# Expert indices of the middle groups beside the next group's first attention tile, attention one step deeper: an encoder block on one core

## The chip, the cores and the metric

One Trainium2 chip, one of its cores. The metric is the device time of one execution in microseconds (us); smaller is better.

## What is computed

One encoder layer over 1024 tokens of width 1024, everything in float32:

```
n  = RMSNorm(h);  z = n @ W_in            # A q|A k|A v|B q|B k|B v|gate A|gate B
A  = dense attention, 8 heads of 64, 2 key heads, q and k normed and rotated
B  = attention in a window of +-128 keys, with sink logit and relative bias
h += W_out( sigmoid(gA) * (A @ P_A) + sigmoid(gB) * (B @ P_B) )
xn = RMSNorm(h)
# experts: 8 heads, 128 x 128 product keys, top 16 each
s1, i1 = top_k(q1 @ keys1, 16);  s2, i2 = top_k(q2 @ keys2, 16)
top, ci = top_k(s1[:, None] + s2[None, :], 16)
e    = i1[ci // 16] * 128 + i2[ci % 16]    # the expert indices
gate = softmax(top)
h += sum over 8 x 16 of gate * gelu(xn . U[e]) * V[e]
y  = RMSNorm(h)
```

U and V are tables of 16384 rows of 4 KB in HBM. A token needs 128 rows of each.

## The kernel before

The 1024 tokens are 8 tiles of 128. They go through the front of the layer in four groups of 1, 2, 3 and 2 tiles (`SIZES`), called groups 0 to 3. The front of a group is, in this order: queries (`queries`: q products, norm and rotation, transposes); attention, all heads of the full kind for all tiles, then all of the windowed kind; gates and branch products (`gating`); the output product; the second RMSNorm; and `retrieve`, which makes product-key scores, picks the best keys (`top_keys`), pairs them (`top_pairs`), and at last works out the expert indices and gates of each tile (`experts_of`, lines 1497 to 1520, with two calls of `pick`).

Experts are done in two ways. The two tiles of group 3 use a dense stage at the end: 128 blocks of the tables pass through TensorE. The other six tiles (`SLOTTED`) gather rows. Their work is cut into 768 slots, 128 a tile. Slot m gathers one U row for each of 128 tokens (GpSimd, an indirect DMA into one of 5 buffers), takes the dot products (VectorE, L1573), gathers the V row of slot m - 22 (`LAG`), and adds it: on VectorE (L1594) or, for some rows, on TensorE (L1002), with a diagonal matrix that ScalarE makes, into two PSUM banks from which VectorE takes the sum later (L1602). Attention uses those banks for its transposes, so no row is added on TensorE there.

The slots of a tile can start when its indices stand. They are laid between the steps of the front of the next group and of the dense stage: `merge` runs one step of the front and then as many slots as `SLOTS` says for it. Every engine follows the same list, each with its own instructions in order. The list comes from `schedule`, which gives each step of `front_steps` (name, TensorE us, VectorE us, MB of weights) slots by a rule of costs, up to the number of slots whose indices are known by then:

```
upto = min(int(spent + 1e-6), SL * sum(SIZES[:i + 1]), total)
```

`SHARE` says what part of the rows placed in a kind of step is added on TensorE: all in "q" and "expert", 0.7 in "key" and "pair", 0.25 in "gate", none in attention ("scores a" is the full kind, "scores b" the windowed one) and none in the dense blocks.

A head of attention takes one step i in each engine's loop, of two halves between which slots may stand. TensorE makes scores(i), then transposes the probabilities of head i - 1, then multiplies those of head i - 2 by the values. VectorE takes the maximum (L1353, L1354), ScalarE the exponentials (L1102) and the copy of the transposes (L1116). Scores and probabilities have two buffers each.

The dense stage ("build", then "block") reads the tables through SyncE's queue. GpSimd's queue has all gathers, in slot order; its first gather for a tile waits for the tile's gates (`s_cidx`).

## Time and profile before

| | us |
|---|---|
| median of 3 runs | 3483.74 |
| lowest, highest | 3474.8, 3484.54 |
| the profiled execution, device time | 3469.68 |
| its span in the trace | 3467.9 |
| busy: TensorE matmul, VectorE | 2818.7 (81%), 2509.7 (72%) |
| busy: GpSimd, ScalarE | 1752.3 (51%), 669.0 (19%) |
| moved by DMA | 1137.24 MB |

The span holds phases with different limits, so the shares of the whole say little; the trace is read by windows. VectorE passes through the phases at these times: the indices of group 0 from 331 us; queries of group 1 from 352, its full attention from 381, its keys until 812, its indices until 857; queries of group 2 until 958, full attention until 1080, the rest until 1617, indices until 1695; queries of group 3, full attention from 1741 to 1823, windowed attention until 1876, indices from 2177 to 2231; building of the dense stage until 2419, then the blocks.

### The profile page before, as it was taken

The numbers are of one execution on the slowest core, as the hardware profiler recorded it, in microseconds if no ns is written. First come the engines' busy times: TensorE is split into PE (matmuls) and PEld (weight loads), VectorE is DVE, ScalarE is ACT, GpSimd is POOL, SyncE is SP. The second block draws the span as 40 slices with busy tenths as digits, with TensorE's granted clock in tenths as the row PEclk, the third lists the DMA queues.
The fourth block names the chain that finished last, engine by engine and source line by source line (L and its number), as shares of the span: only waits on it lengthen the run. The fifth ranks groups of instructions, "written<-read, shape, count | busy, mean of one in ns | idle before, by whom it ended". The sixth has DMA issues, their size and how long they took to land. (4 is left out here: it accounts for less than half of the span.)

```text
span 3467.9 us, 35596 instructions
## 1 busy us (share of the span) xinstructions
PE 2818.7 (81%) x11359; PEld 1923.5 (55%) x11359; DVE 2509.7 (72%) x5177; ACT 669.0 (19%) x1386; POOL 1752.3 (51%) x1540
## 2 busy tenths in 40 slices
PE   7877788784988887887888878566989889888993
PEld 6776567562566545443466655255656555555651
DVE  3317786698598775899897679997666666666667
ACT  2411441111245210201253111142100000000000
POOL 0000556553565665556655655633556556556565
PEclk9988899997999998999998999787999999999996
DMA  5254879996997899998988998878999999999997
GB/s 178 92 194 141 315 251 399 411 341 215 324 330 258 325 395 379 330 319 293 338 297 298 401 379 311 293 269 297 403 406 406 408 405 398 408 405 405 409 409 282
DMA packets 318005, 1137.24 MB, mean 328 GB/s; under 512 B 32963, under 2 KB 64987, under 8 KB 300668
## 3 DMA queue, kind: packets, MB, share of 16 engines
q0 software_dynamic: 221184, 805.40, 62.7%
q1 hardware_dynamic: 96636, 329.57, 24.7%
q8 instruction: 92, 1.51, 0.2%
q14 instruction: 93, 0.76, 0.1%
HBM read 1104.96 MB, written 29.88 MB: 327 GB/s over the span
## 5 line engine op out<-in xcount | busy, mean ns | idle before, releaser
L1670 POOL DMA_INDIRECT ubuf<-in_peer_u_dram,idx x768 | 889.2, 1158 | 1242.3 <-DVE a L1573 656.2
L1670 POOL DMA_INDIRECT vbuf<-in_peer_v_dram,idx x768 | 862.9, 1124 | 450.9 <-issue 208.8
L1573 DVE CUSTOM_DVE_ANT_0 ubuf<-ubuf,xn 128x1024 f32<-128x1024 f32 x768 | 934.2, 1221 | 187.6 <-DMA ubuf<-in_peer_u_dram,idx 181.2
L1594 DVE SCALAR_TENSOR_TENSOR hcur<-vbuf,w,hcur 128x1024 f32<-128x1024 f32 x556 | 714.7, 1285 | 199.7 <-DMA vbuf<-in_peer_v_dram,idx 197.7
L1002 PE MATMUL ps<-vbuf,diag 128*128 128x512 f32 x848 | 464.3, 680 | 190.2 <-DMA vbuf<-in_peer_v_dram,idx 178.3
L1002 PEld LDWEIGHTS ps<-vbuf,diag 128*128 128x128 f32 x848 | 169.8, 216 | 402.4 <-DMA vbuf<-in_peer_v_dram,idx 253.8
L968 PE MATMUL ps<-qxT,wbuf 128*128 128x256 f32 x1376 | 319.4, 386 | 46.5 <-DMA wbuf<-in_peer_v_dram 45.0
L968 PEld LDWEIGHTS ps<-qxT,wbuf 128*128 128x128 f32 x1376 | 266.9, 194 | 122.2 <-DMA wbuf<-in_peer_v_dram 48.3
L976 PE MATMUL ps<-wbuf,arena 128*128 128x512 f32 x520 | 240.4, 606 | 26.3 <-DVE arena L1566 26.3
L887 PE MATMUL ps<-gwide,wbuf 128*128 128x256 f32 (+2 forms) x1024 | 245.0, 395 | 2.7 <-ACT oT L1125 2.7
L928 PE MATMUL ps<-qxT,wbuf 128*128 128x256 f32 (+2 forms) x1024 | 238.4, 388 | 5.3 <-DMA gwide<-in_skt_dram 5.3
L928 PEld LDWEIGHTS ps<-qxT,wbuf 128*128 128x128 f32 x1024 | 181.1, 197 | 72.2 <-issue 23.6
L887 PEld LDWEIGHTS ps<-gwide,wbuf 128*128 128x128 f32 x1024 | 185.3, 202 | 60.3 <-issue 10.4
L848 PE MATMUL ps<-kv,arena 128*128 128x64 f32 x1376 | 177.0, 279 | 2.3 <-ACT arena L1120 2.3
L848 PEld LDWEIGHTS ps<-kv,arena 128*128 128x128 f32 x1376 | 173.0, 201 | 2.9 <-ACT arena L1120 2.9
L976 PEld LDWEIGHTS ps<-wbuf,arena 128*128 128x128 f32 x520 | 98.7, 193 | 134.3 <-issue 96.7
L968 PE MATMUL ps<-qxT,kv 128*128 128x256 f32 x672 | 155.2, 385 | 21.9 <-DMA kv<-in_peer_v_dram 21.9
L968 PEld LDWEIGHTS ps<-qxT,kv 128*128 128x128 f32 x672 | 129.8, 193 | 58.8 <-DMA kv<-in_peer_v_dram 23.6
L904 PE MATMUL ps<-wbuf,gwide 128*128 128x256 f32 x512 | 122.5, 401 | 34.7 <-DMA wbuf<-in_wpk_dram 31.7
L1216 ACT ACTIVATE arena<-ps 128x256 f32<-128x256 f32 x86 | 33.0, 384 | 591.2 <-PE ps L968 591.1
L816 PE MATMUL ps<-kv,qxT 128*128 128x512 f32 x256 | 130.0, 635 | 11.9 <-ACT qxT L1067 11.9
L904 PEld LDWEIGHTS ps<-wbuf,gwide 128*128 128x128 f32 x512 | 103.4, 203 | 57.6 <-DMA wbuf<-in_wpk_dram 33.7
(191 smaller groups left out, 3287.6 us busy)
## 6 DMA issues: line engine op xcount, KB each, us to landing
wbuf<-in_wpk_dram SPq DMA_DIRECT2D x114, 1024.0 KB, 8.0
wbuf<-in_ut_dram SPq DMA_DIRECT2D x86, 512.0 KB, 7.2
wbuf<-in_peer_v_dram SPq DMA_DIRECT2D x86, 512.0 KB, 9.6
kv<-in_ut_dram SPq DMA_DIRECT2D x42, 512.0 KB, 6.9
kv<-in_peer_v_dram SPq DMA_DIRECT2D x42, 512.0 KB, 9.4
ubuf<-in_peer_u_dram,idx POOLq DMA_INDIRECT x768, 8.5
vbuf<-in_peer_v_dram,idx POOLq DMA_INDIRECT x768, 8.7
g_scratch<-kv SPq DMA_DIRECT2D x11, 1024.0 KB, 5.4
```

Of the source, the lines that this page charges most:

```text
L816: ins = pe.matmul(ps[:, 6 * (a % 2) + b, :], q, kaT[:, b * 512:(b + 1) * 512], start=True, stop=True)
L848: ins = pe.matmul(ps[:, 4 + tile % 2, (n % NH) * HD:(n % NH + 1) * HD], pt[:, (b - lo) * P:(b - lo + 1) * P], vab[:, b, kind * P + half * ...
L887: ins = pe.matmul(o[:, 0:n * P], w[:, k, cols], nT[:, k, 0:n * P], start=k == 0, stop=k == DK - 1)
L904: ins = pe.matmul(o[:, 0:WC], mixT[:, k, tt * P:(tt + 1) * P], w[:, k, :], start=k == 0, stop=k == DK - 1)
L928: ins = pe.matmul(o[:, 0:n * P], w[:, k, (i % 2) * P:(i % 2 + 1) * P], qxT[:, k, 0:n * P], start=k == 0, stop=k == DK - 1)
L968: ins = pe.matmul(ps[:, 4 + b % 2, 0:DT], w[:, k, :], qxT[:, k, 0:DT], start=k == 0, stop=k == DK - 1)
L976: ins = pe.matmul(ps[:, DBANK[tt] + j, :], pw[b % 3][:, tt * P:(tt + 1) * P], v[:, j * 512:(j + 1) * 512], start=b == 0, stop=b == NB - 1)
L1002: ins = pe.matmul(acc[:, j * 512:(j + 1) * 512], diag[PE_ROWS[v] % ND][:], vbuf[n % NV][:, j * 512:(j + 1) * 512], start=FIRST_ROW[v], sto ...
L1216: act.activation(pw[b % 3], ps[:, 4 + b % 2, 0:DT], ACT.Gelu).then_inc(s_gl, 1)
L1573: dve.tensor_tensor_reduce(ubuf[n % NU][:], ubuf[n % NU][:], xn[:, b, :], 1.0, 0.0, ALU.mult, ALU.add, a16[:, n // TOPK % 2, k:k + 1]).the ...
L1594: dve.scalar_tensor_tensor(out=h, in0=vbuf[n % NV][:], scalar=w16[:, n // TOPK % 2, n % TOPK:n % TOPK + 1], in1=h, op0=ALU.mult, op1=ALU.a ...
L1670: pool.indirect_dma_start(rows[n % ring][:], None, table[:, :], bass.IndirectOffsetOnAxis(indices[:, n:n + 1], 0)).then_inc(landed[n % rin ...
```

## The change

- The indices and gates of groups 1 and 2 (`deferred`) are no longer worked out at the end of their `retrieve`, but in the first full attention tile of the next group (`late_experts`): five pieces per tile, one in each half step on VectorE, so ten half steps for group 1's two tiles and fifteen for group 2's three. ScalarE's exponentials for them (`gate_exps`) go with them. Groups 0 and 3 stay as they were.
- Scratch for this lies in `oT`, which attention writes first at the end of that tile; ScalarE waits for the gates before it does.
- The bias of windowed attention shares its space with the indices' inputs, so SyncE loads it after that tile, not ahead of the group.
- Attention runs one head deeper: transposes of head i - 2, values of head i - 3, and one step more at the end.
- `schedule` lets slots of a deferred group start only after the 16th "scores a" step of the next front; "scores a" steps with index work have 3.5 us more on VectorE in the table, "end" has 6 steps, `FRONT` is 1.2.
- ScalarE's next queries wait for a new semaphore `s_found`, set by VectorE when the pairs are found.

The slots per phase, counted as dots in the order of the two programs (before / after): front of group 1, 128 / 128, of which 4 / 0 beside its indices; front of group 2: queries 26 / 0, full attention 37 / 60, windowed 13 / 13, its end 1 / 3, gates 55 / 56, output 18 / 19, norm 3 / 4, keys 50 / 53, indices 21 / 0; front of group 3: queries 11 / 12, full attention 25 / 28, windowed 8 / 8, end 2 / 3, gates 32 / 34, output 11 / 11, norm 3 / 3, keys 33 / 36, indices 14 / 15; build 26 / 27, blocks 251 / 255. TensorE adds 212 / 169 rows.

The diff, without the line that makes the semaphore:

```
@@ -67,7 +67,7 @@
 ND = 4
-FRONT = 1.18
+FRONT = 1.2
 SHARE = {"q": 1.0, "qb": 1.0, "gate": 0.25, "branch": 0.25, "wo": 0.25, "norm": 0.5, "sk": 0.5, "key": 0.7, "pair": 0.7, "expert": 1.0,
@@ -140,15 +140,23 @@
 
+def deferred(g):
+
+    return 0 < g < GROUPS - 1
+
+
 def front_steps(g):
...
     out = [("q", 3.5, 4.0, 1 / n)] * (2 * n) + [("qb", 1.75 * n, 0.1, 0.5)] * NPAIR + [("qt", 0.11 * n + 0.3, 0.0, 0.0)] * NPAIR
-    out += [("scores a", 2.0, 0.8, 0.1)] * (2 * n * NH) + [("scores b", 0.8, 0.45, 0.1)] * (2 * n * NH) + [("end", 1.0, 0.3, 0.0)] * 4
+    late = 5 * SIZES[g - 1] if g and deferred(g - 1) else 0
+    out += [("scores a", 2.0, 0.8 + (3.5 if i < late else 0.0), 0.1) for i in range(2 * n * NH)]
+    out += [("scores b", 0.8, 0.45, 0.1)] * (2 * n * NH) + [("end", 1.0, 0.3, 0.0)] * 6
     out += [("gate", 1.75 * n, 0.0, 0.5), ("branch", 0.88 * n, 0.3 * n, 0.25)] * (2 * DK) + [("wo", 3.5, 0.42, 1 / n)] * (4 * n)
...
     out += [("key", 0.9 * n, 0.0, 0.25)] * 2 + ([("key", 0.65 * n, 0.9 * n, 0.17)] * 4 + [("pair", 0.65 * n, 1.35 * n, 0.17)] * 2) * NH
-    out += [("expert", 0.0, 4.3, 0.0)] * (4 * n)
+    if not deferred(g):
+        out += [("expert", 0.0, 4.3, 0.0)] * (4 * n)
     return [(k, p, d, mb, FRONT) for k, p, d, mb in out]
@@ -175,11 +183,15 @@
     for i, steps in enumerate(stages):
-        counts = []
+        counts, heads, norms = [], 0, 0
         for k, *c in steps:
             spent += slots_at(hi, k, *c)
-            assert k != "norm" or i == len(stages) - 2 or done >= SL * (min(sum(SIZES[:i + 2]), SLOTTED) - XB) + LAG
-            upto = min(int(spent + 1e-6), SL * sum(SIZES[:i + 1]), total)
+            norms += k == "norm"
+            assert k != "norm" or not XB <= FIRST[i + 1] + norms - 1 < min(sum(SIZES[:i + 2]), SLOTTED) \
+                or done >= SL * (FIRST[i + 1] + norms - XB) + LAG
+            heads += k == "scores a"
+            known = i + 1 if not deferred(i) or heads >= 2 * NH else i
+            upto = min(int(spent + 1e-6), SL * sum(SIZES[:known]), total)
             counts.append(upto - done)
@@ -340,6 +352,10 @@
         sums = arena[:, 1984:1992]
+        spare = oT[:, :, :].rearrange("p k n -> p (k n)")
+        pick_here = (onehot, cia, cib, ciu, eia, eib, sums)
+        pick_late = (spare[:, 0:2048].rearrange("p (n a) -> p n a", a=16), spare[:, 2048:2176], spare[:, 2176:2304], spare[:, 2304:2432].bitcast(U32),
+                     spare[:, 2432:2560], spare[:, 2560:2688], spare[:, 2688:2696])
 
@@ -598,7 +615,9 @@
                     yield
-                for _ in range(NPAIR + 2 * (2 * NH * n + 2)):
+                for i in range(NPAIR + 2 * (2 * NH * n + 3)):
+                    if g and i == NPAIR + 2 * NH:
+                        load_bias(g)
                     yield
@@ -635,7 +654,7 @@
                         yield
-                for _ in range(4 * n):
+                for _ in range(0 if deferred(g) else 4 * n):
                     yield
@@ -704,8 +723,6 @@
                 merge(g, front(g), slots)
-                if g + 1 < GROUPS:
-                    load_bias(g + 1)
 
@@ -861,16 +878,16 @@
                 wait_free(pe, *[(k, p) for k in ("kt", "kv") for p in range(NT)])
-                for i in range(len(steps) + 2):
+                for i in range(len(steps) + 3):
                     if i < len(steps):
...
                     yield
-                    if 1 <= i <= len(steps):
-                        prob_t(*steps[i - 1])
-                    if i > 3 and (i - 3) % NH == 0:
-                        out_t(steps[i - 4][0] // NH)
-                    if i >= 2:
-                        values(*steps[i - 2])
+                    if 2 <= i <= len(steps) + 1:
+                        prob_t(*steps[i - 2])
+                    if i > 4 and (i - 4) % NH == 0:
+                        out_t(steps[i - 5][0] // NH)
+                    if i >= 3:
+                        values(*steps[i - 3])
                     yield
@@ -935,6 +952,8 @@
                         yield
+                if deferred(g):
+                    return
                 for tt in range(n):
@@ -1070,6 +1089,7 @@
                     wait_full(act, ("sc", g - 1, 2 * NH - 1))
+                    act.wait_ge(s_found, g)
                 for pad in (padA, padB):
@@ -1127,14 +1147,21 @@
                 steps = list(attention_steps(g))
-                for i in range(len(steps) + 2):
+                late = SIZES[g - 1] if g and deferred(g - 1) else 0
+                for i in range(len(steps) + 3):
+                    if 2 <= i <= len(steps) + 1:
+                        prob_copy(*steps[i - 2])
+                    if 2 * i % 5 == 3 and 2 * i // 5 < late:
+                        gate_exps(g - 1, 2 * i // 5)
+                    yield
                     if i < len(steps):
                         exps(*steps[i])
-                    yield
-                    if 1 <= i <= len(steps):
-                        prob_copy(*steps[i - 1])
-                    if i > 3 and (i - 3) % NH == 0:
-                        out_copy(*steps[i - 4])
+                    if (2 * i + 1) % 5 == 3 and (2 * i + 1) // 5 < late:
+                        gate_exps(g - 1, (2 * i + 1) // 5)
+                    if i > 4 and (i - 4) % NH == 0:
+                        if late and i == NH + 4:
+                            act.wait_ge(s_cidx, FIRST[g])
+                        out_copy(*steps[i - 5])
                     yield
@@ -1187,12 +1214,17 @@
                         yield
+                if deferred(g):
+                    return
                 for tt in range(n):
...
                         yield
-                    act.wait_ge(s_gsh, FIRST[g] + tt + 1)
-                    act.activation(top2[:, tt, :], top2[:, tt, :], ACT.Exp).then_inc(s_gex, 1)
-                    yield
+                    gate_exps(g, tt)
+                    yield
+
+            def gate_exps(g, tt):
+                act.wait_ge(s_gsh, FIRST[g] + tt + 1)
+                act.activation(top2[:, tt, :], top2[:, tt, :], ACT.Exp).then_inc(s_gex, 1)
 
@@ -1382,12 +1414,22 @@
                 steps = list(attention_steps(g))
-                for i in range(len(steps) + 2):
+                late = late_experts(g - 1) if g and deferred(g - 1) else iter(())
+                for i in range(len(steps) + 3):
                     if i < len(steps):
                         maxes(*steps[i])
-                    yield
-                    if i >= 2 and (i - 1) % NH == 0:
-                        outputs(*steps[i - 2])
+                    next(late, None)
+                    yield
+                    if i >= 3 and (i - 2) % NH == 0:
+                        outputs(*steps[i - 3])
+                    next(late, None)
+                    yield
+
+            def late_experts(g):
+                for b in range(2):
+                    dve.wait_ge(s_hs[b], 16 * len(range(b, FIRST[g + 1], 2)))
+                for tt in range(SIZES[g]):
+                    yield from experts_of(g, tt, pick_late)
                     yield
@@ -1485,7 +1527,7 @@
 
-            def pick(dst, which, c, tt):
+            def pick(dst, which, c, tt, onehot):
 
@@ -1494,24 +1536,25 @@
 
-            def experts_of(g, tt):
+            def experts_of(g, tt, scratch):
+                onehot, cia, cib, ciu, eia, eib, sums = scratch
                 T = FIRST[g] + tt
...
                 yield
-                pick(eia, 0, cia, tt)
+                pick(eia, 0, cia, tt, onehot)
                 yield
-                pick(eib, 1, cib, tt)
+                pick(eib, 1, cib, tt, onehot)
                 yield
...
                 t3 = top2[:, tt, :].rearrange("p (h s) -> p h s", h=NH)
-                dve.tensor_tensor(onehot[:, 0:NH, :], t3, t3[:, :, 0:1].to_broadcast([P, NH, TOPK]), ALU.subtract).then_inc(s_dve, 1)
-                chain[0] += 1
-                dve.wait_ge(s_dve, chain[0])
+                link(dve.tensor_tensor(onehot[:, 0:NH, :], t3, t3[:, :, 0:1].to_broadcast([P, NH, TOPK]), ALU.subtract))
                 dve.tensor_copy(t3, onehot[:, 0:NH, :]).then_inc(s_gsh, 1)
+                if deferred(g):
+                    yield
                 dve.wait_ge(s_gex, T + 1)
@@ -1530,8 +1573,11 @@
                 wait_free(dve, *[("sc", g, i) for i in range(2 * NH)])
+                dve.nop(nofuse=True).then_inc(s_found, 1)
+                if deferred(g):
+                    return
                 for tt in range(SIZES[g]):
-                    yield from experts_of(g, tt)
+                    yield from experts_of(g, tt, pick_here)
                     if g == GROUPS - 1:
...
                     yield

```

VectorE at the end of group 1's front, before (L1499 to L1518 are the indices, L1573 a dot in two rows, L1310 the next group's queries):

```order
L1495 TENSOR_REDUCE arena<-arena 128x128
L1490 TENSOR_TENSOR arena<-arena,iota 128x2048
L1494 TENSOR_TENSOR arena<-arena 128x2048
L1495 TENSOR_REDUCE arena<-arena 128x128
L1509 SCALAR_TENSOR_TENSOR idx<-arena 128x128
L1511 TENSOR_TENSOR arena<-arena 128x128
L1514 COPY arena<-arena 128x128
L1516 TENSOR_REDUCE arena<-arena 128x8
L1517 RECIPROCAL arena<-arena 128x8
L1518 TENSOR_TENSOR gates<-arena 128x128
L1310 TENSOR_REDUCE hst<-arena 128x4
L1311 TENSOR_SCALAR hst<-hst 128x4
```

VectorE where group 2's first attention tile ends, after the change (L1561 is the last gate row of the indices, L1385 and L1386 the maximum of a head, L1619 a dot, L1640 a row added):

```order
L1561 TENSOR_TENSOR gates<-arena,oT 128x128
L1385 TENSOR_REDUCE st<-ps 128x1
L1386 TENSOR_SCALAR st<-st 128x1
L1385 TENSOR_REDUCE st<-ps 128x1
L1386 TENSOR_SCALAR st<-st 128x1
L1385 TENSOR_REDUCE st<-ps 128x1
L1386 TENSOR_SCALAR st<-st 128x1
L1619 ISA ubuf,a<-ubuf,xn 128x1024
L1619 ISA a 128x1
L1640 SCALAR_TENSOR_TENSOR hcur<-vbuf,w,hcur 128x1024
L1619 ISA ubuf,a<-ubuf,xn 128x1024
L1619 ISA a 128x1
```

The indices now stand between heads, and behind the tile's last head come 35 slots in a row, each a dot and a row, where before slots ran from the queries on.

VectorE at the start of group 3's full attention, before and after:

```order
L1573 ISA a 128x1
L1594 SCALAR_TENSOR_TENSOR hcur<-vbuf,w,hcur 128x1024
L1602 TENSOR_TENSOR hcur<-ps,hcur 128x1024
L1353 TENSOR_REDUCE st<-ps 128x1
L1354 TENSOR_SCALAR st<-st 128x1
L1573 ISA ubuf,a<-ubuf,xn 128x1024
L1573 ISA a 128x1
L1594 SCALAR_TENSOR_TENSOR hcur<-vbuf,w,hcur 128x1024
```

```order
L1385 TENSOR_REDUCE st<-ps 128x1
L1386 TENSOR_SCALAR st<-st 128x1
L1542 TENSOR_SCALAR oT<-arena 128x128
L1543 CAST oT<-oT 128x128
L1544 TENSOR_SCALAR oT<-arena 128x128
L1545 CAST oT<-oT 128x128
L1532 TENSOR_TENSOR oT<-oT,iota 128x2048
L1536 TENSOR_TENSOR oT<-oT,arena 128x2048
L1537 TENSOR_REDUCE oT<-oT 128x128
L1619 ISA ubuf,a<-ubuf,xn 128x1024
L1619 ISA a 128x1
L1640 SCALAR_TENSOR_TENSOR hcur<-vbuf,w,hcur 128x1024
```

A head was followed by a slot; now by index work and a slot, for fifteen half steps.

## Rows read from the trace of the kernel before

**Rows 1.** The page: DMA by slice, queue 0, rows added on VectorE.
```profile
DMA  5254879996997899998988998878999999999997
...
q0 software_dynamic: 221184, 805.40, 62.7%
...
L1594 DVE SCALAR_TENSOR_TENSOR hcur<-vbuf,w,hcur 128x1024 f32<-128x1024 f32 x556 | 714.7, 1285 | 199.7 <-DMA vbuf<-in_peer_v_dram,idx 197.7
```

**Rows 2.** Windows of the trace; columns in the first line.
```profile
core 0: us, PE busy (x) PEld busy (x) DVE busy (x) ACT busy (x) POOL busy (x), PEclk, DMA share, GB/s
352.00:381.00 29.00, 15.90 (x46) 11.17 (x47) 23.62 (x55) 11.11 (x30) 10.88 (x12) 0.68 1.02 408
812.00:857.00 45.00, 14.96 (x36) 6.90 (x36) 37.66 (x42) 8.72 (x10) 13.72 (x10) 0.75 0.43 144
857.00:958.00 101.00, 87.52 (x248) 48.22 (x249) 55.03 (x114) 29.25 (x66) 54.44 (x52) 0.91 0.88 316
958.00:1080.00 122.00, 105.01 (x642) 76.45 (x641) 120.28 (x166) 56.88 (x79) 76.80 (x73) 0.99 0.92 323
1617.00:1695.00 78.00, 53.13 (x98) 20.01 (x98) 73.23 (x91) 13.47 (x30) 58.93 (x42) 0.85 0.85 278
1741.00:1823.00 82.00, 73.03 (x429) 53.04 (x428) 80.21 (x111) 39.42 (x54) 46.82 (x45) 0.95 0.83 290
1823.00:1876.00 53.00, 41.48 (x209) 31.94 (x209) 39.61 (x90) 23.33 (x71) 28.79 (x27) 0.81 0.82 275
2419.00:3467.00 1048.00, 897.90 (x3024) 580.85 (x3024) 704.22 (x930) 63.87 (x161) 622.67 (x510) 0.94 1.01 395
```

**Rows 3.** The same windows, dots (L1573) alone, two records each.
```profile
812.00:857.00 45.00, 5.28 (x10) 0.75 0.43 144
857.00:958.00 101.00, 31.32 (x52) 0.91 0.88 316
958.00:1080.00 122.00, 45.60 (x74) 0.99 0.92 323
1617.00:1695.00 78.00, 25.36 (x42) 0.85 0.85 278
1741.00:1823.00 82.00, 30.81 (x50) 0.95 0.83 290
2419.00:3467.00 1048.00, 307.05 (x498) 0.94 1.01 395
```

**Rows 4.** Timeline, VectorE, indices of tile 0: start us, us, engine, line, operation.
```profile
331.30 0.23 DVE L1499 TENSOR_SCALAR arena<-arena 128x128 uint32<-128x128 uint32 x1
...
348.10 0.29 DVE L1518 TENSOR_TENSOR gates<-arena 128x128 f32<-128x128 f32 x1
```

**Rows 5.** Timeline, VectorE, full attention of group 3: one head, then a slot.
```profile
1771.13 1.22 DVE L1353 TENSOR_REDUCE st<-ps 128x1 f32<-128x1024 f32 x1
...
1772.45 1.22 DVE L1573 CUSTOM_DVE_ANT_0 ubuf<-ubuf,xn 128x1024 f32<-128x1024 f32 x1
...
1774.79 1.22 DVE L1573 CUSTOM_DVE_ANT_0 ubuf<-ubuf,xn 128x1024 f32<-128x1024 f32 x1
```

**Rows 6.** Timeline, TensorE, scores of two heads in a row in group 0.
```profile
140.20 1.94 PE L816 MATMUL ps<-kv,qxT 128*128 128x512 f32 x4
...
144.58 1.94 PE L816 MATMUL ps<-kv,qxT 128*128 128x512 f32 x4
```

**Rows 7.** Timeline, queries: TensorE in groups 0 and 2, ScalarE in group 2.
```profile
115.19 7.31 PE L794 MATMUL ps<-gwide,wbuf 128*128 128x128 f32 x64
...
816.56 3.62 PE L787 MATMUL ps<-wbuf,gwide 128*128 128x256 f32 x16
...
850.55 2.97 ACT L1076 ACTIVATE qxT<-ident 64x1536 f32<-64x1536 f32 x2
```

**Rows 8.** Waits in 1741 to 1823 and 1823 to 1876: us, times, longest.
```profile
DVE st L1353 <- PE ps L816: 6.3, 2, 5.1
...
DVE arena L1363 <- PE ps L823: 5.3, 6, 2.1
```

More of the change, by code:

```diff
@@ L394, in encoder_kernel @@
         s_cidx = sem("s_cidx")
+        s_found = sem("s_found")
         s_gsh = sem("s_gsh")
```

## The prediction, made blind

> **What bounds the kernel now.** I read the page first, for the shape of the whole: after about 310 us the DMA row stands at 8 and 9 in nearly every slice, and nearly all of that is the expert rows: 805.40 MB over 768 slots, 1.049 MB a slot (two gathers of 128 rows) [rows 1]. A slot is one u gather, one dot on VectorE, one v gather and one row added, on VectorE or on TensorE. Then I cut the trace at the places where VectorE passes from phase to phase, and read each stretch by itself [rows 2], with the dots in it [rows 3]; each dot shows as two records, so 50 records are 25 slots. What to see: no single engine bounds the program. The dense stage at the end, 1048 us, is DMA (share 1.01). The first, full attention of a group is VectorE: 120.28 us busy of 122 in group 2 (three tiles), 80.21 of 82 in group 3. The step in which expert indices of group 2 are worked out (1617 to 1695) is VectorE too, 73.23 of 78, but 21 slots run in it, and their v rows are all added on TensorE. The same step of group 1 (812 to 857) holds 5 slots and leaves the DMA at 0.43: that one is an expensive hole. Last I read single instructions, for prices: one tile of expert indices [rows 4], one attention head and one slot on VectorE [rows 5], one head on TensorE when nothing disturbs it [rows 6].
>
> **Prices.** Indices of one tile: 331.30 to 348.39, 17.1 us of VectorE. A slot whose row VectorE adds: from one dot to the next 2.34 us; with the w product and gaps, 2.4. A head of the full attention on VectorE: 1.32 us (1771.13 to 1772.45). The same head on TensorE: 140.20 to 144.58, 4.38 us. The two gathers of a slot at the rate of 352 to 381, 408 GB/s [rows 2]: 1.049 MB / 408 = 2.57 us.
>
> **What the change moves.** Counting dots in the orders of both programs, phase by phase: the plan now puts no slot into the query phase of group 2 and none into its first attention tile, since the indices of group 1 aren't known until then; after that tile's last head 35 slots stand in one block. Up to the end of that attention 188 slots are done, where 191 were. The 21 slots that stood beside the indices of group 2 have to go elsewhere. TensorE gets 169 rows instead of 212, so VectorE adds 599 where it added 556 [rows 1]. I go by marks on VectorE, each as a shift against before.
>
> A. Group 1, up to its last pair search (812 before). The 4 slots that ran beside its indices now come earlier: 4 x 2.4 = +10. The deeper pipeline of attention takes something off; see below, -4. Shift +6.
>
> B. From there to the end of group 2's full attention. Before: 812 to 1080, 268 us, with 5, 26 and 37 slots [rows 2, 3]. Now four pieces. Queries without slots: ScalarE clears the pads, twice 2.97 us; TensorE needs 6 products of 3.62 and three tiles' worth of the 7.31 us group, 22 + 22 [rows 7], while VectorE's part is shorter; with the last transposes and copies 48 us. First tile: VectorE has the indices of two tiles, 34.2, and the five heads between them, 6.6; then three heads at nearly TensorE's pace, less what scores run ahead, about 9: 50. The block of 35: nothing covers it. VectorE says 35 x 2.42 = 85, the DMA 35 x 2.57 = 90, and about 5 slots' rows are already fetched when it begins: I take 88. The other end is what a slot cost in the query phase of before, 101 us for 26 [rows 2, 3], 3.9 us, so up to 136. That stretch was slow because TensorE did both the products and the rows (87.52 of 101), and in the block VectorE adds all rows, so I stay near the floor. Then 16 heads with 25 slots: exactly what 1741 to 1823 held before, 82. Sum 48 + 50 + 88 + 82 = 268: no change, with 8 slots fewer done in it (4 of them in A). Shift +6.
>
> C. The rest of group 2 up to its last pair search: 8 more slots than before (end of attention 2, gates 1, output 1, norm 1, keys 3). Their price is 1.3 us where TensorE adds the row and only a dot is left, 4.2 us if it were the mean of the dense stage (1048 / 249). In these phases either VectorE or the DMA is full: 2.4. +19, with -4 from the depth. Shift +21.
>
> D. The index phase of group 2 disappears: -78, and 5 come back because ScalarE's pads of the next queries are now waited for in the open. Shift -52.
>
> E. Full attention of group 3, 82 before. There VectorE was full, so everything put on it is paid: 16 heads x 1.32 = 21, 28 slots x 2.35 = 66 (25 before), indices of three tiles 51, outputs 2: 140. +58. This takes back most of D. The indices cost the same on VectorE wherever they stand; what D had for nothing was TensorE adding the rows of 21 slots, and attention can't lend it, as the accumulator's banks are in use there. Shift +6.
>
> F. Rest of group 3: 8 slots, +19, depth -3. Shift +22.
>
> G. Build and dense stage: one and four slots more (249 dots in the trace's stretch). The DMA is full, 5 x 2.57 = +13. Shift +35.
>
> For restarts of TensorE after the block and for gaps that a count of busy time never has, +5. **Sum +40**: 3467.9 + 40 = 3508 span, 3510 for that execution. It was 0.4% quicker than the median of the runs (3469.7 against 3483.74), and by the median's scale the answer is 3524.
>
> **Waits that come with it.** GpSimd's first gather for group 1 waits for the gates of its first tile, 22 us into the attention tile instead of before the queries; the last 22 v gathers of tile 0 are queued behind it, and their rows are part of the block. That costs nothing beyond the block, and lets 5 u and 5 v buffers fill ahead of it. ScalarE waits for the end of the pair search before it clears the pads (D's 5 us), and for the group's last gates before it writes oT, whose space holds the scratch: they are done three heads earlier, price nothing. SyncE loads the bias behind the same gates; weights for the gates of the group are queued behind that, and neither is due before windowed attention, over 100 us later. VectorE's wait for the stored residual is for stores made before the key phase, long done.
>
> **Depth.** Before, TensorE does scores(i), transposes(i-1), values(i-2); now one head further back each. In the undisturbed first group a head already takes 4.38 us of unbroken TensorE work [rows 6], nothing to gain. In the attention stretches with slots the most that can come is VectorE's idle time for TensorE: 6.3 us in group 3's full attention, 5.3 in its windowed one [rows 8]. Zero is the other end, as the score banks and the pb buffer stay at two. I take 11 over three groups, of up to some 50 (attention stretches run at their busiest engine).
>
> **TensorE's clock.** 812 to 857 shows what a starved TensorE does: 14.96 us busy of 45, granted 0.75 in the mean, so part of it at 1.2 instead of 2.4 GHz [rows 2]. In the block TensorE has nothing at all. What follows starts slow, a few us; it stays off the path in E while a head on VectorE takes 140 / 16 = 8.8 us, about twice 4.38.
>
> **The DMA's rate.** The trace shows 408 GB/s over 29 us and 395 over the dense stage [rows 2]. The Trainium skill, DMA: Bandwidth & Descriptors, section "Where 436 GB/s comes from", says that for transfers between HBM and SBUF the HBM side binds, at about 358 GB/s for a core. By that a slot would take 2.93 us and the block 103 us instead of 88, the sum +55. The trace disagrees by 50 GB/s, and the sum goes by the trace.
>
> **Rivals.** *Faster: the phases overlap as meant.* Hole 812 to 857 vanishes, the depth brings each attention stretch down to its busiest engine (-50 instead of -11), and slots put into other phases cost only their dot (25 displaced x 1.1 less: -28). +40 - 39 - 28 = -27: 3457 by the profiled run, 3471 by the median. For it: windowed attention has nobody full (39.61 of 53 on VectorE, DMA 0.82). Against it: full attention in groups 2 and 3 has VectorE at 98%. It decides if attention speeds up by more than 40 us in all. The Trainium skill speaks for this one: Perfetto Trace Analysis, "Optimization Strategy", says that where the bound changes over time, interleaving the regimes may help. Here the trace shows the two regimes on the same engine in E, and only the first tile of group 2 has a TensorE that can hide the indices. *The depth doesn't do what it says:* two score buffers hold everything back, gain 0: +51, 3535. *The block starts badly:* five buffers for u and five for v can't hide landing times, a slot costs 3.9 us: +48 more, 3572. *Even:* the sum has about twenty terms of some 2 us; were slots free in keys and gates (C and F at 1.3 us), +40 - 18 - 11 = +11, 3495.
>
> **Chances.** Forecast, with its errors either side, 3500 to 3550: 0.58. Depth without effect is inside it. Block badly started or another stall beyond 3550: 0.16. Even, within 0.3%: 0.14. Faster by over 0.3%: 0.12. 0.3% (10 us) is about what a measurement of this kernel can tell from no change. So faster 0.12, same 0.14, slower 0.74. The range reaches to part of the even case and of the bad block: 3482 to 3566.
>
> **What would show it.** In the profile after: a block of dots with no matmul beside it for 85 to 95 us, near 915 to 1005, and before it 70 us with the DMA nearly empty; no VectorE phase of indices after group 2's keys; full attention of group 3 near 140 us with VectorE over 95% busy and the DMA near half; 599 rows added on VectorE; the dense stage some 10 us longer. I'm wrong if full attention of group 3 takes under 110 us, if the block takes over 110, or if windowed attention shrinks by more than 5 us a group.

## The result and the profile after

The changed kernel takes 3519.51 us (median of 6; 3514.07 to 3525.85), the kernel before 3478.82 (6 runs, 3471.23 to 3484.54). Run against run the ratio is 1.0126, 95% interval 1.0111 to 1.0140: 1.3% slower, some 44 us. Forecast was 3524, in 3482 to 3566.

The profiled executions lie a little further apart than the medians: 3467.9 and 3521.6 us of span, +53.7. So the marks below carry some 10 us more than the change costs, and single phases differ by a few us from one execution to the next. Marks are starts of VectorE's phases; the second is the end of the last pair search.

| mark | before | after | shift | forecast |
|---|---|---|---|---|
| indices of group 0 | 331.3 | 340.4 | +9 | 0 |
| group 1's last pair search ends (A) | 811.4 | 834.6 | +23 | +6 |
| full attention of group 2 begins | 958.2 | 873.5 | -85 | -92 |
| it ends (A, B) | 1079.7 | 1113.1 | +33 | +6 |
| queries of group 3 (C, D) | 1695.0 | 1670.8 | -24 | -52 |
| full attention of group 3 ends (E) | 1823.1 | 1854.6 | +31 | +6 |
| dense stage is built (F) | 2230.9 | 2279.7 | +49 | +22 |
| end (G) | 3467.9 | 3521.6 | +54 | +40 |

The forecast for full attention's start is part A and B's queries: 818 + 48 = 866.

Windows of the trace after, at its own phase marks: queries of group 2, its first attention tile, the block of 35 slots, the other 16 heads, full attention of group 3, windowed attention of group 3, dense blocks. They answer to [rows 2].

```profile
core 0: us, PE busy (x) PEld busy (x) DVE busy (x) ACT busy (x) POOL busy (x), PEclk, DMA share, GB/s
841.00:873.00 32.00, 27.71 (x92) 16.81 (x91) 18.32 (x54) 14.26 (x35) 0.00 (x0) 0.92 0.33 115
873.00:924.00 51.00, 34.67 (x145) 22.76 (x143) 42.61 (x47) 13.60 (x21) 13.79 (x10) 0.75 0.31 103
924.00:1029.00 105.00, 12.98 (x71) 10.51 (x69) 88.11 (x114) 10.15 (x14) 82.79 (x66) 0.56 0.92 335
1029.00:1113.00 84.00, 70.39 (x413) 52.50 (x413) 80.97 (x112) 37.34 (x52) 57.30 (x55) 0.91 0.95 351
1716.00:1855.00 139.00, 83.34 (x402) 58.97 (x401) 136.55 (x169) 39.66 (x56) 60.48 (x54) 0.74 0.66 231
1855.00:1911.00 56.00, 42.41 (x241) 32.04 (x241) 40.16 (x92) 25.88 (x75) 30.51 (x27) 0.88 0.68 224
2463.00:3521.00 1058.00, 900.18 (x3024) 585.15 (x3024) 711.52 (x942) 63.46 (x161) 630.36 (x518) 0.93 1.01 396
```

The dots in four of them (two records each), to be set beside [rows 3]:

```profile
924.00:1029.00 105.00, 43.16 (x70) 0.56 0.92 335
1029.00:1113.00 84.00, 30.77 (x50) 0.91 0.95 351
1716.00:1855.00 139.00, 34.47 (x56) 0.74 0.66 231
...
2463.00:3521.00 1058.00, 311.80 (x506) 0.93 1.01 396
```

What to see: 83 us of queries and first tile (841 to 873 and 873 to 924) with no dot and the DMA at a third; then 105 us in which VectorE and GpSimd work and TensorE has 12.98 us; then full attention of group 3, 139 us with 28 slots where 82 held 25, VectorE 136.55 of 139 busy and TensorE's granted clock down to 0.74. The dense stage took 1058 us for 253 dots, before 1048 for 249 [rows 2, 3].

Four rows of VectorE's timeline that carry the marks: the end of group 1's last pair search, first norm of group 2's queries, first head, and the first head behind the block.

```profile
834.17 0.42 DVE L1527 FIND_INDEX8 arena<-arena 128x8 uint32<-128x256 f32 x1
...
841.30 0.42 DVE L1342 TENSOR_REDUCE hst<-arena 128x4 f32<-128x256 f32 x1 [6.70 <-ACT arena L1061]
...
873.50 1.22 DVE L1385 TENSOR_REDUCE st<-ps 128x1 f32<-128x1024 f32 x1 [10.02 <-PE ps L833]
...
1028.70 1.22 DVE L1385 TENSOR_REDUCE st<-ps 128x1 f32<-128x1024 f32 x1
```

From the page: DMA by slice, and the rows added on VectorE, 599 for 556 [rows 1].

```profile
DMA  5245879994598899988777999888999999999997
...
L1640 DVE SCALAR_TENSOR_TENSOR hcur<-vbuf,w,hcur 128x1024 f32<-128x1024 f32 x599 | 769.8, 1285 | 189.7 <-DMA vbuf<-in_peer_v_dram,idx 187.4
```

The tenth and eleventh digits of the DMA row (about 790 to 970 us) were 6 and 9 before [rows 1] and are 4 and 5 now: what was a short dip has become a hole.

**The block.** The forecast gave it 88 us, 2.5 a slot; it took 104, from the first dot at 924.4 to the head at 1028.70, 3.0 a slot. Waits from 930 to 1021 (engine, line, releaser: us in total, times, longest), and one row of VectorE:

```profile
PE ps L850 <- ACT arena L1136: 89.0, 1, 89.0
...
POOL vbuf L1716 <- issue: 8.8, 29, 0.3
...
DVE hcur L1640 <- DMA vbuf<-in_peer_v_dram,idx: 8.3, 14, 1.0
DVE ubuf L1619 <- DMA ubuf<-in_peer_u_dram,idx: 5.6, 9, 0.9
```

```profile
990.79 1.29 DVE L1662 SCALAR_TENSOR_TENSOR hcur<-hcur,st,gfin 128x1024 f32<-128x1024 f32 x1
```

Of the 104 us VectorE is busy for 87.4 and waits, 23 times, 13.9 for rows to land. The rest, about 3 us, are waits in the last norm of tile 0 (the row above ends it, 988 to 992), which stood in group 2's queries before. GpSimd waits for no buffer; its idle time between gathers is 0.3 us each, put down to its own issue.

The rate wasn't one throughout. Two stretches of the block, 950 to 990 and 1005 to 1020, with what the queue of the gathers (q0: packets, MB) moved in each:

```profile
950.00:990.00 40.00, 0.00 (x0) 0.00 (x0) 29.16 (x36) 2.30 (x4) 32.23 (x26) 0.50 0.92 322
...
q0 software_dynamic: 3530, 12.86, 91.6%
```

```profile
1005.00:1020.00 15.00, 0.00 (x0) 0.00 (x0) 10.43 (x14) 0.54 (x2) 12.26 (x10) 0.50 1.04 401
...
q0 software_dynamic: 1249, 4.56, 77.1%
```

Until about 948 VectorE takes a slot every 2.37 us from buffers filled ahead. From 950 to 990 nothing but gathers loads: 322 GB/s, and 1.049 MB / 322 GB/s is 3.26 us a slot (3.4 from dot to dot). From 1005 to 1020 SyncE's loads run beside the gathers: the sum is 401 GB/s, but the gathers' part is 4.56 MB, 304 GB/s, and a slot takes 3.6 us. The 408 GB/s on which the forecast's 2.57 us rested was such a sum; of its 11.83 MB half were gathers (before, 352 to 381):

```profile
q0 software_dynamic: 1624, 5.93, 51.7%
q1 hardware_dynamic: 1577, 5.89, 50.6%
```

### The profile page after: what moved, and what is told of

It reads as the page before. It is cut to its first block and busy times, and to the rows that moved or that the text cites. A ratio compares the mean times of both kernels' runs of the same rounds, so it can differ in the third digit from the quotient of the medians.

```text
span 3521.6 us, 35221 instructions
## 1 busy us (share of the span) xinstructions
PE 2767.3 (79%) x11187; PEld 1918.4 (54%) x11187; DVE 2558.0 (73%) x5219; ACT 654.3 (19%) x1345; POOL 1772.0 (50%) x1540
## 3 DMA queue, kind: packets, MB, share of 16 engines
q0 software_dynamic: 221184, 805.40, 61.4%
## 5 line engine op out<-in xcount | busy, mean ns | idle before, releaser
L1716 POOL DMA_INDIRECT vbuf<-in_peer_v_dram,idx x768 | 881.2, 1147 | 426.9 <-issue 211.3
L1619 DVE CUSTOM_DVE_ANT_0 ubuf<-ubuf,xn 128x1024 f32<-128x1024 f32 x768 | 934.8, 1221 | 152.6 <-DMA ubuf<-in_peer_u_dram,idx 145.9
L1640 DVE SCALAR_TENSOR_TENSOR hcur<-vbuf,w,hcur 128x1024 f32<-128x1024 f32 x599 | 769.8, 1285 | 189.7 <-DMA vbuf<-in_peer_v_dram,idx 187.4
L1021 PE MATMUL ps<-vbuf,diag 128*128 128x512 f32 x676 | 374.3, 688 | 132.4 <-DMA vbuf<-in_peer_v_dram,idx 131.9
L1021 PEld LDWEIGHTS ps<-vbuf,diag 128*128 128x128 f32 x676 | 136.6, 218 | 285.7 <-DMA vbuf<-in_peer_v_dram,idx 171.8
L833 PE MATMUL ps<-kv,qxT 128*128 128x512 f32 x256 | 149.5, 717 | 76.8 <-ACT arena L1122 64.1
L865 PEld LDWEIGHTS ps<-kv,arena 128*128 128x128 f32 x1376 | 180.4, 208 | 3.0 <-ACT arena L1140 3.0
L987 PE MATMUL ps<-qxT,kv 128*128 128x256 f32 x672 | 156.1, 387 | 28.3 <-DMA kv<-in_peer_v_dram 28.3
L850 PE MATMUL ps<-ident,arena 128*128 128x128 f32 x512 | 76.7, 300 | 108.9 <-ACT arena L1136 108.9
L850 PEld LDWEIGHTS ps<-ident,arena 128*128 128x128 f32 x512 | 68.2, 157 | 150.9 <-issue 149.2
```

The lines of the kernel that those rows point to most:

```text
L833: ins = pe.matmul(ps[:, 6 * (a % 2) + b, :], q, kaT[:, b * 512:(b + 1) * 512], start=True, stop=True)
L850: ins = pe.transpose(ps[:, 2 + b // 4, (b % 4) * P:(b % 4 + 1) * P], pb[:, a % 2, b * P:(b + 1) * P], ident[:])
L865: ins = pe.matmul(ps[:, 4 + tile % 2, (n % NH) * HD:(n % NH + 1) * HD], pt[:, (b - lo) * P:(b - lo + 1) * P], vab[:, b, kind * P + half * ...
L987: ins = pe.matmul(ps[:, 4 + b % 2, 0:DT], w[:, k, :], qxT[:, k, 0:DT], start=k == 0, stop=k == DK - 1)
L1021: ins = pe.matmul(acc[:, j * 512:(j + 1) * 512], diag[PE_ROWS[v] % ND][:], vbuf[n % NV][:, j * 512:(j + 1) * 512], start=FIRST_ROW[v], sto ...
L1619: dve.tensor_tensor_reduce(ubuf[n % NU][:], ubuf[n % NU][:], xn[:, b, :], 1.0, 0.0, ALU.mult, ALU.add, a16[:, n // TOPK % 2, k:k + 1]).the ...
```

## Experiments

The number given first is the ratio to the kernel before with its 95% interval, from runs on the same chip.

### The depth

The kernel before with only this edit on TensorE, and the same shift by one head on ScalarE and VectorE:

```
-                for i in range(len(steps) + 2):
+                for i in range(len(steps) + 3):
...
-                    if 1 <= i <= len(steps):
-                        prob_t(*steps[i - 1])
+                    if 2 <= i <= len(steps) + 1:
+                        prob_t(*steps[i - 2])
...
-                    if i >= 2:
-                        values(*steps[i - 2])
+                    if i >= 3:
+                        values(*steps[i - 3])
```

> The kernel before, with only the attention pipeline one head deeper (and two more end steps in the plan for it). My theory from the profile after: the depth costs 9 us in group 0, where the change from full to windowed attention now runs in series, and gives back a few us in the stretches with slots, so +5 us against before (0 to +12), windowed attention of group 0 going from 28 to 37 us on VectorE. Rival, depth pays: -15 us or better, and whatever the change loses is all in the indices.

Measured: 0.9997 (0.9984 to 1.0011). The depth alone is worth nothing either way, within 5 us. Group 0's windowed attention, full attention of group 1, and its output product:

```profile
157.00:188.00 31.00, 25.70 (x152) 21.88 (x153) 7.26 (x30) 13.48 (x38) 0.00 (x0) 0.79 0.00 1
382.00:456.00 74.00, 65.60 (x396) 49.18 (x395) 66.92 (x102) 38.49 (x53) 45.97 (x44) 0.96 0.88 304
620.00:668.00 48.00, 26.44 (x104) 21.12 (x104) 26.65 (x41) 3.83 (x9) 20.74 (x21) 0.82 0.97 376
```

The first took 28.0 us before and takes 30.9 now; the second 76.9 before and 73.6 now, a little of the gain that was looked for; the third 39 before and 47.5 now, as TensorE waits 17.6 us there for its weights (10.3 before). Together that is 8 us more, which other phases of this profile give back; by the runs the sum is nothing.

The other way round, the changed kernel with the old depth (the edit above reversed, the index work's places kept):

> The changed kernel with the old depth of the attention pipeline; indices stay in the next group's first tile. My theory: the depth is no help to the indices, since VectorE is the engine that is full, so this is 0 to 9 us quicker than the changed kernel, +32 to +41 us against before. Rival, the depth covers the index work for TensorE and ScalarE: then it is at least 15 us slower than the changed kernel, +55 us against before.

Measured: 1.0108 (1.0089 to 1.0126). The intervals overlap with those of the full change; if anything it is quicker without the depth, as expected. Full attention of group 3 took 140 us, 139 with the depth: the depth doesn't help the index work.

The +9 us at the first mark had looked like the depth's doing. Group 0's windowed attention, which runs without slots, in the profile after and before:

```profile
159.00:196.00 37.00, 32.41 (x151) 28.24 (x151) 7.16 (x29) 13.38 (x38) 0.00 (x0) 0.60 0.00 1
```

```profile
159.00:187.00 28.00, 21.78 (x139) 18.43 (x140) 7.02 (x30) 12.43 (x37) 0.00 (x0) 0.88 0.00 1
```

The phase takes 37.2 and 28.0 us, at a granted clock of 0.60 and 0.88. Products with values of the same shapes, after and before:

```profile
170.28 3.51 PE L865 MATMUL ps<-kv,arena 128*128 128x64 f32 x16
```

```profile
163.42 1.90 PE L848 MATMUL ps<-kv,arena 128*128 128x64 f32 x16
```

3.51 us against 1.90 for the same 16 products: TensorE stood at its lower level (1.2 instead of 2.4 GHz) there in this execution. In all profiles of this case the phase's time goes with the clock. The five without the depth have 28.0 or 28.1 us at 0.88. Of the nine with it, seven have 30.8 to 31.1 at 0.79, one has 28.3 at 0.88, and the one after has 37.2 at 0.60. So at the same clock the depth costs 0.3 us here, by the one profile that has it; 3 us come with the lower clock that most profiles with the depth show, and 6 more belong to this one profile.

### Which index move costs what

```
 def deferred(g):
-    return 0 < g < GROUPS - 1
+    return g == 2
```

> The changed kernel with only group 2's indices moved. My theory: an index phase of 78 us goes, full attention of group 3 grows by 56, 16 slots that ran in that phase go elsewhere at 2.4 us: +17 us, and +5 from the depth, so +15 to +28 us against before, with full attention of group 3 near 138 us. Rival, attention hides the indices: full attention of group 3 stays near 90 us and the kernel is 20 us quicker than before.

Measured: 1.0036 (1.0020 to 1.0052), 12.5 us. Slower, as expected, though less so. Full attention of group 3:

```profile
1693.00:1831.00 138.00, 82.04 (x396) 58.03 (x395) 133.63 (x164) 36.89 (x53) 56.92 (x50) 0.73 0.61 209
```

138 us with VectorE at 133.63. The trade is as forecast: an index phase of 78 us goes, 56 us come back here, and the slots of that phase must go elsewhere. Where this plan put them matters. Queries of group 2:

```profile
860.00:979.00 119.00, 99.95 (x272) 52.39 (x273) 62.16 (x126) 29.99 (x71) 69.71 (x64) 0.92 0.88 317
```

They hold 32 slots and take 119.7 us; with the depth alone they hold 26 and take 101.7. These 18 us for 6 slots are most of the 20.7 by which this profile is longer than that of the depth alone. The plan's factor is 1.2 here and 1.18 there, which no run separates from the move.

With `return g == 1` and the plan's factor at 1.25 (at 1.2 the plan doesn't have enough slots done for the fifth tile's norm):

> The changed kernel with only group 1's indices moved into the next group's first attention tile; group 2's are where they were. The plan's factor is 1.25 here, so that enough slots are done by the second norm of group 2; this also moves 17 slots out of the dense stage into the fronts. My theory: the hole of before is traded for a first tile without slots and a block of 35 slots in which TensorE stands still, about even in time but with 8 slots fewer done: +20 to +30 us against before. Rival, filling the hole pays and all the loss is group 2's: 0 or below.

Measured: 1.0013 (1.0001 to 1.0025). Between my theory and the rival, nearer the rival. Since the factor had moved with it, two more kernels were made. The changed kernel with 1.25:

```
-FRONT = 1.2
+FRONT = 1.25
```

> The changed kernel with the plan's factor at 1.25 instead of 1.2: 10 to 12 slots go from the dense stage into the fronts. It asks whether the kernel with only group 1's indices moved was near the time of before because of its factor 1.25, or because of the indices. If a slot costs the same in the fronts (2.4 us) as in the dense stage (it measured 27 us for 13 slots, 2.1), the factor is worth nothing: within 5 us of the changed kernel, 3515 to 3524. Rival, the factor is what helped: -15 us or better.

Measured: 1.0112 (1.0094 to 1.0130), not to be told from the change itself. With both moves the factor makes no difference. And the kernel before with 1.25, with tile 0's slots evened out as in a kernel further down:

> The kernel before with tile 0's slots spread over the whole of group 1's front (that alone was -3 us, within its interval) and the plan's factor at 1.25, without any index move or depth. It tells the factor from the moves: if it is quicker than the kernel with group 1's indices moved (3481), that kernel's time owes nothing to the move. I expect 3465 to 3478.

Measured: 1.0061 (1.0042 to 1.0080), outside what I expected and slower than the kernel with group 1's move. At the factor 1.25, then, group 1's move doesn't cost anything. The reason stands in the query phase of group 2, into which that plan puts 31 slots where before has 26, and in the dense stage:

```profile
860.00:982.00 122.00, 103.89 (x280) 53.52 (x281) 61.32 (x124) 31.41 (x70) 68.03 (x67) 0.93 0.91 341
2477.00:3494.00 1017.00, 888.74 (x3024) 585.04 (x3024) 654.72 (x878) 58.93 (x155) 555.35 (x478) 0.94 1.00 392
```

For the first, 122 us against 101 [rows 2] (104 in its twin with 1.18): 3.7 us for each of 5 more slots, with TensorE 103.89 of 122 busy. The dense stage gives back 31 us [rows 2] for 16 slots, 1.9 each. With group 1 moved, 17 fewer than in the changed kernel's dense stage:

```profile
2465.00:3486.00 1021.00, 889.73 (x3024) 582.98 (x3024) 664.61 (x890) 63.01 (x161) 571.68 (x487) 0.94 1.00 395
```

1021 against 1058, 2.2 us a slot.

Now the parts don't add: group 2's move 0.36%, group 1's 0.13%, depth 0, together 1.26%. Group 2's move costs 1.0% when group 1's is made too (1.0112 against 1.0013, both at 1.25). What the marks show: from its first query to its indices (or, where these moved, to group 3's queries), group 2's front grows by 26 us for 11 more slots in the kernel with group 2's move alone (against the depth alone), and by 35 us for 9 more slots where group 1's was moved as well (1.25 in both). Group 1's move closes queries and first tile to slots, so the ones from group 2's index phase are pressed into fewer steps. That is an argument from marks; no run isolates it.

### Is VectorE the path in group 3's attention

Both index selections made twice for group 2's tiles:

```
+                if g == 2:
+                    pick(eia, 0, cia, tt, onehot)
                 pick(eia, 0, cia, tt, onehot)
                 yield
+                if g == 2:
+                    pick(eib, 1, cib, tt, onehot)
                 pick(eib, 1, cib, tt, onehot)
```

> The changed kernel with both index selections made twice for group 2's three tiles, 3 x 2 x 6.97 = 42 us more work on VectorE in group 3's full attention; the result is the same. If VectorE is the path there, as the prediction's step E says, all of it is paid: +35 to +42 us against the changed kernel. If attention has room for index work, as the rival said, +10 us or less.

Measured: 1.0241 (1.0219 to 1.0262), 40 us above the changed kernel's 1.0126 by the ratios. The stretch:

```profile
1712.00:1892.00 180.00, 83.02 (x396) 58.86 (x395) 177.19 (x186) 39.63 (x56) 60.16 (x53) 0.69 0.51 177
```

180 us, where the change has 138.4: +41.9 for 42 us of added work, VectorE 177.19 of 180. Every us of index work laid there is paid.

### The hole and the block

At most two slots a half step in group 2's front; counts by phase are the same:

```
+            if i == 1:
+                upto = min(upto, done + 2)
             counts.append(upto - done)
```

> The changed kernel with at most two slots in a half step of group 2's front, so that the block of 35 becomes two slots a half step over the following heads; all counts by phase stay as they are. In the profile after, the block took 102 us, 2.9 us a slot, with GpSimd issuing gathers without a break, VectorE 80 of 97 us busy and TensorE idle. My theory: once heads stand between the slots, VectorE's 1.3 us a head fall into the gaps that the gathers leave it, so the stretch from the first slot to the end of full attention goes from 189 us to about 175: -10 to -20 us against the changed kernel. Rival, the block is as good as anything since VectorE and the gathers are full either way: within 4 us of the changed kernel.

Measured: 1.0091 (1.0070 to 1.0112), some 12 us better than the change. Key phase of group 1, queries of group 2, its full attention; and dots:

```profile
701.00:835.00 134.00, 118.45 (x464) 84.83 (x463) 123.45 (x490) 17.72 (x41) 56.06 (x52) 0.96 0.79 289
835.00:867.00 32.00, 27.70 (x90) 16.39 (x89) 18.32 (x54) 14.40 (x36) 0.00 (x0) 0.93 0.34 115
867.00:1092.00 225.00, 145.92 (x623) 98.99 (x622) 210.11 (x271) 65.74 (x91) 146.60 (x129) 0.72 0.83 304
```

```profile
701.00:835.00 134.00, 37.92 (x62) 0.96 0.79 289
...
867.00:1092.00 225.00, 74.14 (x120) 0.72 0.83 304
```

Full attention, first tile to last, takes 225 us with 60 slots, 240 with the block: the gathers' slower pace is covered when heads stand between.

Then slots for the hole itself: tile 0's 128 are spread up to the end of group 2's first tile (`early` are the steps up to there), 25 of them taken from group 1's front, besides the spread:

```
+    hold = SL * SIZES[0] / sum(slots_at(hi, *c) for c in early)
...
-            upto = min(int(spent + 1e-6), SL * sum(SIZES[:known]), total)
+            upto = min(int(spent * (hold if i == 0 or i == 1 and heads < 2 * NH else 1.0) + 1e-6), SL * sum(SIZES[:known]), total)
```

> The changed kernel with two edits to the plan: 25 of tile 0's 128 slots are held back and laid beside group 2's queries and first attention tile, where none stood; and the block of slots after that tile is cut to two a half step. Both index moves stay. My theory: the 71 us in which the DMA stood at a third are then used, 25 slots x 2 us come off the phases ahead and 25 x about 1.3 us are added to the queries and the tile: with the 12 us of the spread about -25 us against the changed kernel, 3490 to 3500. Rival, VectorE is full in the first tile and the slots only change place: no better than the spread alone, 3505.

Measured: 1.0147 (1.0124 to 1.0170): not 12 us better than the spread but 19 worse. The same stretches:

```profile
686.00:810.00 124.00, 109.50 (x418) 77.08 (x417) 116.05 (x477) 19.42 (x43) 53.48 (x54) 0.94 0.84 296
810.00:868.00 58.00, 52.96 (x164) 31.93 (x165) 35.68 (x82) 17.79 (x45) 29.27 (x26) 0.94 0.85 306
868.00:1118.00 250.00, 148.87 (x623) 101.57 (x622) 238.64 (x307) 65.94 (x91) 161.28 (x141) 0.69 0.83 303
```

```profile
686.00:810.00 124.00, 32.99 (x54) 0.94 0.84 296
810.00:868.00 58.00, 15.59 (x26) 0.94 0.85 306
868.00:1118.00 250.00, 88.83 (x144) 0.69 0.83 303
```

The DMA is now at 0.85 in the queries instead of 0.34, and nothing is won: 13 slots there cost 27 us (59.0 for 31.7), the 12 in full attention 25, and the 25 that were taken out of group 1's front had cost only 24 together. They lay there beside products and with part of their rows on TensorE. An idle DMA isn't a free place when TensorE (52.96 of 58) or VectorE (238.64 of 250) is full.

The same two edits with only group 1's move:

> The same two edits to the plan with only group 1's indices moved; group 2's are where they were (factor 1.25, as in the earlier kernel with group 1 alone). My theory: group 2's move is a loss by itself, group 1's is even, and filling the gap of 71 us beside it is the gain: -10 to -20 us against before, 3455 to 3468. Rival: 3475 or more, no version of this change beats the kernel before.

Measured: 1.0122 (1.0100 to 1.0145). My theory is wrong again, and it is 38 us slower than the kernel with group 1's move and no such edits.

### A version quicker than both

The opposite hint, slots before the hole are cheap and slots in the queries dear, led back to the kernel before. First, tile 0's slots spread evenly over group 1's front, 13 beside its index phase instead of 4:

```
+    first = sum(slots_at(hi, *c) for c in stages[0])
+    even = SL * SIZES[0] / first
...
+        if i == 1:
+            spent = first
...
-            spent += slots_at(hi, k, *c)
+            spent += slots_at(hi, k, *c) * (even if i == 0 else 1.0)
```

> The kernel before, with nothing but tile 0's 128 slots spread evenly over group 1's front, so that 13 instead of 4 stand beside its index phase and 9 fewer ahead of it; all later counts are those of before. My theory: 9 rows move from VectorE to TensorE or into time in which the DMA was idle: the index phase grows by some 11 us, the phases ahead of it shrink by some 18 to 22, -5 to -12 us against before. Rival, the hole costs nothing because later slots catch up: no difference.

Measured: 0.9992 (0.9981 to 1.0003): undecided. The queries begin 6.6 us earlier in its profile, and later phases give it back. Then also the 11 slots that the plan lets catch up in group 2's queries, laid beside its windowed attention (in place of `spent = first`):

```
+            if i == 1 and k == "scores b":
+                spent += (first - SL * SIZES[0]) / (2 * SIZES[2] * NH)
```

> A version meant to beat both, without an index move and without the depth: the kernel before, with tile 0's slots spread over the whole of group 1's front, and with 11 slots that the plan lets catch up in group 2's query phase laid beside its windowed attention instead; all counts after that are those of before. In the query phase the plan adds the rows on TensorE, which is full there: 101 us for 26 slots before, and with 5 or 6 more slots 18 us longer, 3 us or more a slot. Windowed attention has VectorE at 60 us of 81 and the DMA at 0.71. My theory: queries shrink by 30 to 35 us, windowed attention grows by 18 to 25, so -6 to -15 us against before. Rival, a slot costs the same wherever it stands: within 4 us of before.

Measured: 0.9970 (0.9958 to 0.9983), 3466.63 us against 3474.48: by the ratio 10 us quicker than before, by the medians 8, without an index move or the depth. That it beats the even spread alone isn't shown, as the two intervals touch. Queries, full attention and windowed attention of group 2, and dots:

```profile
850.00:925.00 75.00, 69.48 (x217) 41.69 (x218) 39.34 (x88) 21.14 (x49) 36.51 (x35) 0.93 0.92 342
925.00:1054.00 129.00, 109.07 (x639) 79.49 (x638) 121.36 (x169) 63.80 (x87) 75.90 (x73) 0.95 0.84 296
1054.00:1150.00 96.00, 70.22 (x344) 50.23 (x343) 86.40 (x168) 40.18 (x110) 68.52 (x58) 0.85 0.92 319
```

```profile
850.00:925.00 75.00, 17.97 (x30) 0.93 0.92 342
925.00:1054.00 129.00, 45.51 (x74) 0.95 0.84 296
1054.00:1150.00 96.00, 34.28 (x56) 0.85 0.92 319
```

Queries take 74 us with 15 slots (101 with 26), windowed attention 96 with 28 (81 with 17): 2.4 us a slot where they left, 1.4 where they went. Full attention took 8 us more (129.5) with the same 37 dots and 37 rows on VectorE: it waits 11.1 us for scores there instead of 7.1, and tile 0's last norm, 4 us, now falls into it. So this profile is 22 us ahead of the even spread's at the end of full attention, level with it at group 2's indices (1610.9 and 1610.7), and 2 us longer in all. It is also the slowest of this kernel's 11 runs; the gain rests on the runs, and the profile doesn't place it.

## Why the prediction was right

The sign, the size (+44 against a forecast of +40) and most of the large terms held. Three terms were mis-sized: the block (88 for 104), the front of group 1 with the queries behind it (two errors that met), and the depth (a gain of 11 for none). That the total came out 4 us from the forecast is luck in part: in the profiles, which the terms are sums of, the forecast is 14 us short.

- **A**, +6: the last pair search ends at 834.6, 17 us later than the forecast's 818. Of these, 9 are there at group 0's indices: 3 go with the lower clock of most profiles with the depth, 6 with the still lower one of this execution. The rest lies in group 1's front. Other profiles with the same slots there have 826 to 829.
- **B**. Queries: 48 forecast, 39 measured from that mark, since TensorE's products had begun at 822.5, beside the pair search; the forecast counted them from its end. This hides more than half of A's error. First tile: 50 forecast, 50.9. The 16 heads behind the block: 84 for 82. **The block, 88, is the term that was missed most: 104.** Its rate, 408 GB/s, was the sum of gathers and other loads; gathers alone moved 322, and beside other loads 304. The prediction's opening reading, that nearly all of the DMA's work is expert rows, has the same fault: they are 805.40 of 1137.24 MB. Also, tile 0's last norm (4 us) had no term. The prediction set the Trainium skill's 358 GB/s (DMA: Bandwidth & Descriptors, "Where 436 GB/s comes from") beside its 408 and went by the trace. By the page's figure the block is 103 us, near what was measured, but not for its reason: the gathers alone were slower than that (322), and mixed loads faster (401 in the block, 396 over the dense stage after).
- **C and D** together: -57.6 between their marks, forecast -58. Index phase 78 us gone, 5 back for the pads.
- **E**: 138.4 us, forecast 140, and the doubled selections show the reason, VectorE, to be right. The DMA was at 0.66 there, not near half.
- **F**: +17 for +16. **G**: +5 in this profile for +13 and 5 of gaps. Its price, 2.57 us a slot in the dense stage, is a little high: three pairs of profiles give 1.9, 2.2 and 2.5.
- **Depth**: 11 us of gain were put in over three groups. Alone it is 0.0% +-0.14. The loss that goes with the small gain, waits for weights and a lower clock in group 0, was not foreseen.
- **Rivals**. Faster, by phases that overlap: refuted where it matters, in E. (Its times are miscounted: -27 gives 3443 by the profiled run and 3457 by the median, not 3457 and 3471.) One of its signs did show once: group 2's windowed attention shrank by 5.4 us, while group 1's shrank by 0.7 and group 3's grew by 3.5. That the depth does nothing: this one was the case, at 0, inside the forecast's range. A block at 3.9 us a slot: no, 3.0; five buffers were enough that GpSimd never waited for one. Even, by slots free elsewhere: no, though tile 0's slots in group 1's front cost only about 1 us each.

In the profiles the errors are: A +17, queries -9, block +16, dense stage with its gaps -13, all others +3 together: +14. The runs put the change 10 us lower than the profiles do, which brings the 14 down to 4. What stays open is why the two index moves cost 0.7% more together than one by one.

## What to carry to other kernels

Work moved off a phase of its own is only hidden where the engine it needs has room: here the index work needed VectorE. One of the two attention tiles could take it only because no slot could stand there, and in the other VectorE was full: there all of it was paid, together with the rows that TensorE used to add beside it. Count, for the phase that is removed, what ran under it for nothing; it has to run somewhere, and the price of that place (here 1 to 3.7 us for the same slot) decides more than an idle DMA does. Price a place by adding or taking a few units there, as the last kernels did.

## What the runs showed of the hardware

Gathers of 4 KB rows by GpSimd, with nothing else loading, moved 322 GB/s (950 to 990 after, DMA share 0.92), with GpSimd issuing without a break: 26 gathers in 32.23 us, 1.24 each, and 0.3 between. A gather took GpSimd between 0.93 and 1.97 us in that block. With SyncE's loads beside them the same core moved 395 to 408 GB/s in all, but the gathers' part of it was no larger: 304 GB/s of 401 in the block. Whether GpSimd's issue or the DMA engines set the 322 wasn't tried.

TensorE's granted clock differed between executions in a phase with the same work, and the phase's time with it: group 0's windowed attention with the depth took 28.3 us at 0.88, 30.8 to 31.1 at 0.79 and 37.2 at 0.60. In the last, 16 products took 3.51 instead of 1.90 us, at 1.2 instead of 2.4 GHz.
